# Twenty of the 22 block pairs of the second FFN's up product as seven half-size products each

## What was changed

The a and b blocks of a pair and the two halves of depth and of tokens form a 2 x 2 block product, which is computed with seven half-size products (4 slices of depth, 256 tokens, 3 matmuls each) instead of eight, with four sums of weight quarters and four sums of token quarters beside them. The weight sums (128x512) are GpSimd's, the token sums GpSimd's and VectorE's; each quarter or sum has its own high and low part, in a ring of twelve half-block slots in place of the two whole blocks, filled eight products ahead. The quarters A11, A12 and A22 are split straight from `raw`. The products' results are collected from PSUM by ScalarE copies and VectorE additions. The order of the products of neighbouring pairs is interleaved (`order2`). All of it is unrolled instead of looped. The first two pairs stay as they were. `last_down` takes the first five slices of its first two blocks before their sixth. The loops of `ffn` for this FFN, on all engines, are removed. The core of the diff:

```diff
+CH2 = [range(0, 6), range(6, 14), range(14, 20)]
+RING2 = 12
+AHEAD2 = 8
+START2 = (2, 0, 2)
+def order2(c):
+    pairs, out = CH2[c], [(CH2[c][0], A11), (CH2[c][0], A12)]
+    for q in pairs:
+        more = q != pairs[-1]
+        out += [(q, S2), (q, S3)] + [(q + 1, A11)] * more + [(q, S1), (q, A22)] + [(q + 1, A12)] * more + [(q, S4)]
+    return out
+ORDER2 = [order2(c) for c in range(3)]
+AT2 = {p: n for n, p in enumerate(sum(ORDER2, []))}
+FIRST2 = [AT2[CH2[c][0], A11] for c in range(3)]
+DOWN2 = [2 * FCH[0], 2 * (FCH[0] + FCH[1]) + KT, 2 * HID + 2 * KT]
...
+def place2(q, pos):
+    c = chunk2(q)
+    return (START2[c] + AT2[q, pos] - FIRST2[c]) % RING2
...
+def first_copies(i):
+    return 6 if i < 0 else min(i + 7 + (i >= 3) + (i >= 5), i + AHEAD2 + 1)
...
+        def weight_part2(q, pos):
+            a, b = pair_blocks(q)
+            if pos in (A11, A12):
+                return raw[:, a.raw, 4 * pos:4 * pos + 4]
+            if pos == A22:
+                return raw[:, b.raw, 4:8]
+            return sums2[{S1: 4 * (q % 2), S2: 1, S3: 2, S4: 3}[pos]][:]
+        def bank2(q, i):
+            return ps[:, i if i else 3 - q % 2 * 3, 0:HALF]
...
+            def weight_sums2(q):
+                blks = pair_blocks(q)
+                for b in blks:
+                    g.wait_ge(w_loaded[b.raw], (b.load + 1) * 16)
+                a1, a2 = raw[:, blks[0].raw, 0:4], raw[:, blks[0].raw, 4:8]
+                b1, b2 = raw[:, blks[1].raw, 0:4], raw[:, blks[1].raw, 4:8]
+                s1, s2, s3, s4 = (weight_part2(q, pos) for pos in (S1, S2, S3, S4))
+                done = 4 * (N_SEVEN + q)
+                if q == 0:
+                    g.wait_ge(s("x_new"), X_AT["o"] + 2 * KT)
+                    g.wait_ge(s("ss_ready"), SS_AT["o"] + 2)
+                else:
+                    g.wait_ge(s("u_lo"), SLOTS + AT2[q - 1, S3] + 1)
+                g.tensor_tensor(s3, a1, b1, ALU.subtract).then_inc(s("s_add"), 1)
+                if q == 1:
+                    g.wait_ge(s("g_ready"), HID + N_CONV + 1)
+                if q >= 2:
+                    g.wait_ge(s("u_lo"), SLOTS + AT2[q - 2, S1] + 1)
+                g.tensor_tensor(s1, b1, b2, ALU.add).then_inc(s("s_add"), 1)
+                if q == 0:
+                    g.wait_ge(s("sq_used"), 6 * KT)
+                else:
+                    g.wait_ge(s("u_lo"), SLOTS + AT2[q - 1, S2] + 1)
+                g.wait_ge(s("s_add"), done + 2)
+                g.tensor_tensor(s2, s1, a1, ALU.subtract).then_inc(s("s_add"), 1)
+                if q:
+                    g.wait_ge(s("u_lo"), SLOTS + AT2[q - 1, S4] + 1)
+                g.wait_ge(s("s_add"), done + 3)
+                g.tensor_tensor(s4, a2, s2, ALU.subtract).then_inc(s("s_add"), 1)
+            weight_sums2(0)
+            for k in range(4):
+                g.wait_ge(s("h_full"), 5 * KT + k + 1)
+                g.wait_ge(s("t_add"), 16 + k // 2 + 1)
+                g.tensor_tensor(f_sum[:, k, xhalf(0)], f_sum[:, k, xhalf(1)], f_sum[:, k, xhalf(0)], ALU.subtract).then_inc(s("t_add"), 1)
+            for k in range(4):
+                g.wait_ge(s("h_full"), 5 * KT + 4 + k + 1)
+                g.wait_ge(s("h_ready"), 5 * KT + k + 1)
+                g.wait_ge(s("t_add"), 20 + k + 1)
+                g.tensor_tensor(f_sum[:, k, xhalf(1)], f_sum[:, 4 + k, xhalf(1)], f_sum[:, k, xhalf(1)], ALU.subtract).then_inc(s("t_add"), 1)
+            g.wait_ge(s("t_lo"), 6)
+            for q in range(1, N_SEVEN):
+                weight_sums2(q)
...
+            def weights_hi(q, pos):
+                c = chunk2(q)
+                n, at_ = AT2[q, pos] - FIRST2[c], place2(q, pos)
+                if n >= RING2:
+                    a.wait_ge(s("u_mm"), SLOTS + AT2[q, pos] - RING2 + 1)
+                elif c == 0 and n >= 4:
+                    a.wait_ge(s("gemm_done"), B_FFN2 + (3, 1, 2, 4)[n // 2 - 2])
+                elif c and at_ >= 8:
+                    a.wait_ge(s("gemm_done"), down2(c - 1, 6 + (at_ - 8) // 2).n + 1)
+                elif c:
+                    a.wait_ge(s("u_mm"), SLOTS + FIRST2[c])
+                if pos in (S1, S2, S3, S4):
+                    a.wait_ge(s("s_add"), 4 * (N_SEVEN + q) + {S3: 1, S1: 2, S2: 3, S4: 4}[pos])
+                else:
+                    blk = pair_blocks(q)[int(pos == A22)]
+                    a.wait_ge(w_loaded[blk.raw], (blk.load + 1) * 16)
+                a.activation(slot2(True, q, pos), weight_part2(q, pos), ACT.Copy).then_inc(s("u_hi"), 1)
...
+            def gate_round2(q):
+                a.wait_ge(s("p_gate"), 2 * (N_SEVEN + q) + 2)
+                a.activation(g2_hi[:, hid2(q)], ps[:, 4, :], ACT.Copy).then_inc(s("g_rounded"), 1)
+            def after_product2(q, pos):
+                n = AT2[q, pos]
+                if pos != A12 and pos not in (S1, A22):
+                    a.wait_ge(s("u_mm"), SLOTS + n + 1)
+                if pos == A11:
+                    if q >= 2:
+                        a.wait_ge(s("p_gate"), 2 * (N_SEVEN + q) - 3)
+                    a.activation(f_pa[q % 2][:], bank2(q, 0), ACT.Copy).then_inc(s("p_copy"), 1)
+                if pos == S2:
+                    a.wait_ge(s("p_sum"), 3 * (N_SEVEN + q))
+                    a.activation(f_pb[:, 0], bank2(q, 0), ACT.Copy).then_inc(s("p_copy"), 1)
+                if pos == S3:
+                    if q == 0:
+                        a.wait_ge(s("nrm_ready"), 6 * KT)
+                    a.activation(f_pb[:, 1], bank2(q, 2), ACT.Copy).then_inc(s("p_copy"), 1)
+                if pos == A12:
+                    a.wait_ge(s("p_sum"), 3 * (N_SEVEN + q) + 1)
+                    a.activation(f_pa[q % 2][:], f_pa[q % 2][:], ACT.Silu).then_inc(s("p_silu"), 1)
+                if pos == S4:
+                    if q == 0:
+                        a.wait_ge(s("x_new"), X_AT["o"] + 2 * KT)
+                    a.wait_ge(s("p_gate"), 2 * (N_SEVEN + q))
+                    a.activation(f_px[:], bank2(q, 0), ACT.Silu).then_inc(s("p_silu"), 1)
+            def ffn2():
+                weights_hi(0, S2)
+                weights_hi(0, S3)
+                token_hi2(0)
+                a.preload_act_table_set(SILU_SET)
+                token_hi2(1)
+                first_silu(0)
+                token_hi2(2)
+                first_round(1)
+                first_silu(2)
+                token_hi2(3)
+                weights_hi(*ORDER2[0][4])
+                first_round(3)
+                weights_hi(*ORDER2[0][5])
+                for c in range(3):
+                    order, pairs = ORDER2[c], CH2[c]
+                    for i, (q, pos) in enumerate(order):
+                        after_product2(q, pos)
+                        lo, hi = (first_copies(i - 1), first_copies(i)) if c == 0 else (i + AHEAD2, i + AHEAD2 + 1)
+                        for p in order[lo:hi]:
+                            weights_hi(*p)
+                        if i + AHEAD2 in (len(order), len(order) + 2):
+                            if i + AHEAD2 == len(order):
+                                a.sem_inc(s("w_hi"), 2 * len(pairs))
+                            a.wait_ge(s("u_mm"), SLOTS + AT2[q, pos] + 1)
+                            split(down2(c, (i + AHEAD2 - len(order)) // 2))
+                        if pos == S2 and q != pairs[0]:
+                            gate_round2(q - 1)
...
+            def weights_lo(q, pos):
+                if chunk2(q) == 0 and AT2[q, pos] in (0, 2):
+                    v.wait_ge(s("h_ready"), 5 * KT if AT2[q, pos] == 0 else 6 * KT)
+                src = weight_part2(q, pos)
+                v.wait_ge(s("u_hi"), SLOTS + AT2[q, pos] + 1)
+                v.tensor_tensor(slot2(False, q, pos), src, slot2(True, q, pos).bitcast(F32), ALU.subtract).then_inc(s("u_lo"), 1)
+                if pos == S4:
+                    v.wait_ge(s("u_lo"), SLOTS + AT2[q, pos] + 1)
+                    v.sem_inc(s("w_split"), 2)
+            def token_values():
+                for i in range(4):
+                    f = [x[:, 2 * i:2 * i + 2, xhalf(0)].bitcast(F32) for x in (f_hi, f_lo)]
+                    v.tensor_tensor(f_sum[:, 2 * i:2 * i + 2, xhalf(0)], f[0], f[1], ALU.add).then_inc(s("t_add"), 1)
+            def token_sums2():
+                v.wait_ge(s("t_add"), 28)
+                v.wait_ge(s("h_ready"), 6 * KT)
+                v.tensor_tensor(f_sum[:, 4:8, xhalf(1)], f_sum[:, 4:8, xhalf(1)], f_sum[:, 0:4, xhalf(0)], ALU.subtract).then_inc(s("t_lo"), 1)
+                v.wait_ge(s("t_lo"), 5)
+                v.tensor_tensor(f_sum[:, 4:8, xhalf(0)], f_sum[:, 4:8, xhalf(0)], f_sum[:, 4:8, xhalf(1)], ALU.subtract).then_inc(s("t_lo"), 1)
+            def token_lo2(i):
+                v.wait_ge(s("t_hi"), 4 + i + 1)
+                v.wait_ge(s("t_lo"), 6)
+                x, hi, lo = token_sum2(i)
+                v.tensor_tensor(lo, x, hi.bitcast(F32), ALU.subtract).then_inc(s("t_lo"), 1)
...
+            def gate2(q, half_):
```

(177 more changed lines are left out.)

108 lines of the change are left out of this document (65 added, 43 removed).

## The computation

```python
h = rmsnorm(x, pre_g) * (1 + scale) + shift           # 512 tokens x 1024
a, b = jnp.split(h @ w_gu, 2, axis=-1)                # w_gu: 1024 x 5632, so 2 x 22 blocks of 128
y = (jax.nn.silu(a) * b) @ w_down                     # w_down: 2816 x 1024
x = x + 0.5 * gate * rmsnorm(y, post_g)
```

## The kernel as it stood

| | before |
| --- | --- |
| median of 3 runs | 1921.43 us (1920.65 to 1922.58) |
| the profiled execution, its time | 1924.11 us |
| its span | 1922.4 us |
| mean granted TensorE clock | 0.996 |

### One profiled run, no edit

How to read it: one execution, slowest core, us unless ns; L and a number is a source line. 1 busy time by engine, 2 the same in 40 slices (tenths; PEclk the granted TensorE clock), 3 DMA queues, 4 the chain that set the end, 5 groups by cost and what they waited for, 6 DMA issues and landing times.

```text
span 1922.4 us, 30414 instructions
## 1 busy us (share of the span) xinstructions
PE 1873.6 (97%) x11233; PEld 1720.1 (89%) x11233; DVE 1167.9 (61%) x1918; ACT 893.4 (46%) x1637; POOL 412.7 (21%) x314
## 2 busy tenths in 40 slices
PE   8899999999998999999999999999999999999997
PEld 5899999999997799999999999987888888888887
DVE  6758787878666765567766776676333543233336
ACT  6534242424457655557655665564223542222223
POOL 0713141323100200256345634540000000000000
PEclk9999999999999999999999999999999999999999
DMA  8233435553423410011111111112334313333332
GB/s 325 67 121 123 130 110 164 175 189 117 143 77 113 124 53 1 27 35 61 49 40 36 55 49 49 33 33 66 98 98 141 100 45 91 96 97 99 99 98 77
DMA packets 52221, 178.09 MB, mean 93 GB/s; under 512 B 6820, under 2 KB 10020, under 8 KB 51888
## 3 DMA queue, kind: packets, MB, share of 16 engines
q1 hardware_dynamic: 48864, 162.46, 26.0%
q0 software_dynamic: 3280, 14.60, 2.4%
HBM read 170.17 MB, written 4.24 MB: 91 GB/s over the span
## 4 chain that ended last, share of the span: by engine, by line
PE 84%; DVE 6%; ACT 5%; issue 2%; POOL 1%; DMA 1%; SPq 0%; ACTq 0%; DVEq 0%
PE ps L2283 61%; PE ps L2482 14%; PE ps L2287 4%; PE ps L2764 1%; PE ps L2688 1%; DMA raw<-W 1%; DVE d_os L2183 1%; DVE d_c L2051 1%; PE ps L2718 1%; PE ps L2820 1%; ACT w_hi L776 1%; ACT L1294 0%; DVE w_lo L1475 0%; DVE m_prod L1837 0%; ACT c_u L875 0%
## 5 line engine op out<-in xcount | busy, mean ns | idle before, releaser
L1475 DVE TENSOR_TENSOR w_lo<-raw,w_hi 128x1024 fp32r<-128x1024 f32 (+1 forms) x137 | 167.9, 1226 | 233.8 <-ACT w_hi L776 233.8
L776 ACT ACTIVATE w_hi<-raw 128x1024 fp32r<-128x1024 f32 x137 | 144.7, 1056 | 340.8 <-PE ps L2283 338.8
L2283 PE MATMUL ps<-h_hi,w_hi 128*128 128x512 f32 (+2 forms) x736 | 245.2, 372 | 9.4 <-DVE h_lo L1545 3.0
L2283 PE MATMUL ps<-h_lo,w_hi 128*128 128x512 f32 (+2 forms) x736 | 241.0, 360 | 0.0
L2283 PE MATMUL ps<-h_hi,w_lo 128*128 128x512 f32 (+2 forms) x736 | 232.1, 356 | 0.0
L2283 PEld LDWEIGHTS ps<-h_hi,w_hi 128*128 128x128 f32 x736 | 132.8, 188 | 29.9 <-DVE h_lo L1545 6.7
L2283 PEld LDWEIGHTS ps<-h_hi,w_lo 128*128 128x128 f32 x736 | 135.9, 188 | 13.5
L2283 PEld LDWEIGHTS ps<-h_lo,w_hi 128*128 128x128 f32 x736 | 136.0, 188 | 12.9 <-issue 1.2
L2283 PE MATMUL ps<-f_hi,w_hi 128*128 128x512 f32 (+1 forms) x352 | 135.0, 384 | 3.2 <-ACT Y L1417 1.9
L2283 PE MATMUL ps<-g_hi,w_hi 128*128 128x384 f32 (+2 forms) x444 | 132.9, 346 | 1.7 <-DVE g_lo L1793 1.0
L2283 PE MATMUL ps<-f_hi,w_lo 128*128 128x512 f32 (+1 forms) x352 | 133.9, 380 | 0.0
(11 more groups left out here) (391 smaller groups left out, 4635.3 us busy)
## 6 DMA issues: line engine op xcount, KB each, us to landing
raw<-W SPq DMA_DIRECT2D x221, 512.0 KB, 3.6
w_mod<-WMOD SPq DMA_DIRECT2D x68, 512.0 KB, 3.7
g_row<-g_rows POOLq DMA_DIRECT2D x8, 768.0 KB, 4.5
X<-XT SPq DMA_DIRECT2D x4, 768.0 KB, 7.9
a_sw<-i_n POOLq DMA_DIRECT2D x40, 64.0 KB, 1.9
w_first<-WMOD SPq DMA_DIRECT2D x4, 512.0 KB, 11.9
X<-XT SPq DMA_DIRECT2D x1, 2048.0 KB, 14.0
x_spill<-X POOLq DMA_DIRECT2D x1, 2048.0 KB, 8.4
```

Of the source, the lines that this page charges most:

```text
L776: a.activation(hi, src, ACT.Copy).then_inc(s("w_hi"), 1)
L1475: v.tensor_tensor(lo, src, hi.bitcast(F32), ALU.subtract).then_inc(s("w_split"), 1)
L2283: return pe.matmul(out, lhsT, rhs, start=start, stop=stop)
```

## Expected

The prediction took TensorE to bound the second FFN. It summed 16.5 us saved, less 5 us of stalls at the switch and 2.5 us later, to 9 us gained: 1912 us, range 1905 to 1922.

## Timing with the edit

Run time went up by 1.4%.

The change makes the kernel slower: 1949.33 us (median of 4 runs, 1946.05 to 1950.31) against 1921.05 us (median of 4, the three of before and one more), ratio 1.0143, 95% interval 1.0125 to 1.016. The profiled execution took 1946.05 us, its span is 1944.4 us, 22.0 us more than before.

What follows compares the result with a forecast made beforehand.

Steps and rivals of the forecast that it cites:

- TensorE's part: Second FFN, 20 pairs: 960 matmuls become 1680 narrower ones, 217.6 to 201.6 us, 16.0 us less if TensorE never waits.
- VectorE's share of a pair: Second FFN, beside TensorE's 10.1 us a pair: VectorE's low parts, additions and products take 8.9 us, 88%, and barely fit.
- The way to the other side: Slower case: VectorE and GpSimd slow each other, low parts 1.1 us, pair 10.5 us, total 1925 us; chance of slower 0.13.
- The reload of the raw weight buffers: Second FFN's chunks: both raw buffers of a pair load again only after its last low part, costing 2 to 3 us.
- The switch from the plain pairs to the products: After the first two pairs: token sums, their parts and first weight copies stall TensorE 5 us, the ring starting nearly empty.
- The interleaved last down product: Last down product of the second FFN: its interleaved start saves perhaps 0.5 us more.

Runs made afterwards that it cites:

- stand-in sums: Four unused 128x512 GpSimd subtractions a pair, between two small buffers, added to the kernel without weight sums and with early reload: 1921.24 us, 0.9996 of the kernel before.

## Review

### Why the prediction was wrong

It said 1912 us, range 1905 to 1922, 75% for faster; measured were 1949.33 against 1921.05 us. The main cause: GpSimd's four weight sums a pair and VectorE's low parts, both reading SBUF, block each other. A low part (VectorE's subtraction that forms the low half of a weight quarter or sum) takes 0.69 us alone; 56 of the 140 in the changed kernel began during a GpSimd operation, took 1.4 to 1.8 us and ended 0.55 us after it, which makes 1.05 us on average. Without the sums the kernel took 1915.1 us, 34 us less. With the sums left out and the raw weight buffers loaded again early it took 1908.9 us; with the real sums put back into that kernel, computed and not used, 1940.3 us; with memsets, which write but read nothing, in their place 1909.7 us.

Point by point:

- *TensorE's part was right.* 960 matmuls at 0.227 us were to become 1680 at 0.120 us, 217.6 to 201.6 us. With sums and late reload out of the way the 20 pairs took 204.5 us, 13.2 us less than before; the last six took 60.47 us for 504 matmuls, exactly the pace assumed. That kernel ran at 1908.9 us, 13.5 us under the one before, run beside it. The gain is there; it is less than what the work beside it costs.
- *The failed step is VectorE's share of a pair: "8.9 us, 88%. ... They fit, barely".* It was added up from mean durations of the first FFN, where GpSimd makes the same sums: three low parts of raw quarters at 1.06 us, four of sums at 0.73 us, five operations of 0.42 us and one of 0.69 us. These means already hold blocking. In the trace before, 18 of the 70 low parts behind them (15 of raw quarters, 3 of sums) began under a GpSimd sum, and each ended 0.55 us after it; the other 52 take 0.69 us. A pair lasts 84 x 0.1735 us = 14.6 us there (matmuls of 384 columns), so four sums, 5.8 us, cover two fifths of it. In 10.1 us they cover more: 56 of 140 low parts are hit in place of 18 of 70, and all seven average 1.05 us. That makes 7 x 1.05 + 5 x 0.42 + 0.69 = 10.1 us, all of TensorE's pair. A mean that holds another engine's blocking was carried over, into a shorter period, as if it were the price of the operation. One of the 18 and the sum that it met:

```profile
351.29 1.79 DVE L1654 TENSOR_TENSOR w_lo<-raw,w_hi 128x512 fp32r<-128x512 f32 x1
```

```profile
351.23 1.30 POOL L644 TENSOR_TENSOR sums<-raw 128x512 f32<-128x512 f32 x1
```

- *The way to the other side was named, but too cheap.* It had VectorE and GpSimd slow each other until all seven low parts take 1.1 us and a pair 10.5 us, and put that at 1925 us. (Its terms, 1921.4 - 16.5 + 5 + 2.5 + 20 x 0.4, add up to about 1920.) The mechanism was the right one, and the low parts came out at 1.05 us; but a pair took longer: of the 17 distances within a chunk from a pair's first product with a weight sum (S2) to that of the next pair 10 are 11.5 to 12.9 us, two 15.9 and five, four of them the first two of a chunk, 10.1 to 11.1. It missed the hand-off between two engines that work in order. Once in a pair ScalarE's Silu waits for an addition that stands behind VectorE's low parts, and VectorE's next low part waits for the copy behind that Silu. In a pair of 12.61 us VectorE worked 10.7 us, sat idle 1.17 us for ScalarE's copies and 0.78 us for a copy that waited for a load. So VectorE was busy only 184.0 of the 236.6 us and set the pace all the same.
- *The reload of the raw weight buffers was sized at 2 to 3 us and cost 8.7 us* in the product stages (236.6 to 227.9 us when both raw blocks were released as soon as their readers were done; that kernel took 1934.6 us). The prediction saw that both blocks wait for the pair's last low part; it missed that the first quarter of the pair after next is copied as the third copy after it, while the load takes 3.5 us. With short low parts the same late reload costs 5.1 us (209.6 against 204.5 us), nearly all of it in the first chunk.
- *The switch from the plain pairs to the products was put at 5 us of stalls, and came out near that, but partly by another cause.* The last 120 matmuls of the plain pairs took 21.1 us against 16.7 before. TensorE was idle 3.3 us in place of 1.1, and busy 17.8 us in place of 15.7 for the same matmuls, at a granted clock of 0.84 in place of 1.00. Without the sums that stretch took 16.9 us, with memsets in their place 17.0, so these 4.3 us come with the blocking too: VectorE's first two normalising products (128x256) there take 2.92 us together where they took 0.76 us. What the ring, nearly empty at first, costs by itself is 2.6 us in the first chunk (63.07 us against 60.5 at TensorE's pace, sums and late reload gone).
- *The interleaved last down product was to save 0.5 us*: it took 38.84 us against 38.75, so it saved nothing.

The sum of the product stages as measured, in us: 201.6 at TensorE's pace, 204.5 without sums and with early reload, 214.8 with stand-in sums of 1.17 us that nobody uses, 227.9 with the real sums in use, 236.6 with the late reload too. The 35.0 us are 2.9 + 10.2 + 13.2 + 8.7. The third term goes with the longer real sums (1.52 us): computed and unused they give 232.9 us, and even where they are used no weight copy waits for one once the reload is early, so waiting for their results costs nothing that shows. The cost sets in where VectorE's work fills the pair: in the last six pairs low parts of 0.93 us on average (the stand-in sums) cost nothing, 60.47 us, and low parts of 1.06 us (the real ones, early reload) cost 4.4 us, 64.84.

### What to carry to other kernels

Trading TensorE work for sums on GpSimd is paid on VectorE where its operations take two operands from SBUF. Read the shortest duration of an operation as its price, the mean as price plus neighbours, and work out the overlap again for the new, shorter period. Where two engines hand work to each other in order, add that idle time to the fuller one's share before calling it a fit. When a new order interleaves neighbouring pairs, ask of each late reload which copy needs it first in that order, not only which reader releases it last.

### What the runs showed that I had not expected

- What counts is that GpSimd reads, not that it is busy. Memsets for 101.4 us of the product stages cost nothing (1909.7 against 1908.9 us), subtractions for 82.0 us cost 12.4 us.
- The blocking is whole: a low part that began 0.08 us after a sum ended 0.55 us after the sum, 1.76 us instead of 0.69, and wherever in the sum a low part began, it ended 0.54 or 0.55 us after it. It goes the other way too: GpSimd's first sum, which began at 1548.21 us beside four additions of VectorE in a row, took 3.89 us where the shortest took 1.27 us. The Trainium skill, SBUF — State Buffer, "SBUF: two separate sides", calls it an exclusive lock for the whole instruction and not a shared bandwidth; both durations agree.
- The granted TensorE clock was 0.84 between 1560 and 1575 us of the changed kernel's trace and 0.91 between 1720 and 1740 us, parts of it at 1.2 in place of 2.4 GHz. Between 1545 and 1560 us TensorE had been busy only 11.7 us. Around the first stretch (1551 to 1572 us) the lower clock cost 2.1 us (17.8 against 15.7 us busy for the same matmuls), in the second an estimated 1.8 us at most (0.09 x 20). In the kernel without sums and with early reload the clock stays 1.00 through both stages. That TensorE's waits brought the clock down is likely from this, but not shown.
